# A two-layer hybrid trunk in float32: the turn between experts reordered, weights repacked as contiguous tiles

### What is the reference?

```python
D_MODEL, SEQ, D_FF, N_EXPERTS, TOP_K = 1024, 256, 3584, 8, 2

def moe_swiglu(h, w_router, we1, we3, we2):
    x = h.reshape(T, D)
    top_val, top_idx = lax.top_k((x @ w_router).astype(jnp.float32), TOP_K)
    gates = jax.nn.softmax(top_val, axis=-1)
    ...
    def body(y, inp):
        tok, g, e = inp
        xb = x_pad[tok]
        hid = jax.nn.silu(xb @ we1[e]) * (xb @ we3[e])
        return y.at[tok].add((hid @ we2[e]) * g[:, None].astype(xb.dtype)), None

def reference(x, ...):
    for i in range(DEPTH):
        x = x + hybrid_mixer(rmsnorm(x, g_mix), w_in, b_f, mix_gain, w_out, cos, sin)
        h = rmsnorm(x, ffn_norms[i])
        x = x + (swiglu(h, *ffn_params[i]) if i % 2 == 0 else moe_swiglu(h, *ffn_params[i]))
    return rmsnorm(x, final_norm)
```

### Which lines change?

The gate transposes of an expert write bank 3 instead of bank 2, and the w3 product waits for the hidden rows only. The gather of the next expert is split into two parts, behind tiles 31 and 33. The scatter runs in the format of the weight products, from a high part `y_hi` (ScalarE) and a low part `y_lo` (VectorE) of the result, with a 0/1 matrix; the gate is applied when VectorE adds the block. Three blocks are scattered behind tile 3 and one behind tile 5, and their additions stand before single halves instead of in a row. All weights are laid out beforehand so that each tile is one contiguous block of 1 MB. ScalarE's function tables are loaded by four instructions in set places instead of wherever a function needs one.

```diff
 PASSES = -(-S // CAP)
-SCATTER_BANKS = (1, 3, 4, 5)
-SCATTER, SPREAD = 3, 21
+SCATTER_BANKS = (1, 4, 5, 1)
+LAST_BANKS = (1, 4, 5, 0)
+SCATTER, SCATTER_REST, SPREAD = 3, 5, 21
+GATHER = (31, 33)
...
+EXP_AND_LN, SILU = 6, 18
...
-        gated = work[:, o:o + TT * CAP].rearrange("p (t c) -> p t c", t=TT)
+        chosen = work[:, o:o + TT * CAP].rearrange("p (t c) -> p t c", t=TT)
         o += TT * CAP
-        spread = work[:, o:o + S]
+        expert_rows = work[0:2 * NE, o:o + S]
         o += S
-        y_sb = work[:, o:o + D]
+        spread = in_work("spread", o, [P, S])
+        o += S
+        y_hi = in_work("y_hi", o, [P, D])
+        o += D
...
+
+
+            return bank[2 + t] if tokens == TT else bank[3]
+
         def halves(n):
...
-                if len(src.shape) == 4:
-
-                    shaped = raw[:, n % RAW_SLOTS, :].rearrange("p (k s c) -> p k s c", k=src.shape[1], s=2)
-                    for u in range(2):
-                        sp.dma_start(shaped[:, :, u, :], src[:, :, u, :]).then_inc(tile_in[n % RAW_SLOTS], 16)
-                else:
-                    shaped = raw[:, n % RAW_SLOTS, :].rearrange("p (k c) -> p k c", k=src.shape[1])
-                    sp.dma_start(shaped, src).then_inc(tile_in[n % RAW_SLOTS], 16)
...
+                sp.dma_start(raw[:, n % RAW_SLOTS, :], src).then_inc(tile_in[n % RAW_SLOTS], 16)
...
+                for i in range(MIX_TILES):
+                    load(MIX0[layer] + i, a[f"l{layer}_mix"][i])
...
+                    for j in range(PER_FFN):
+                        load(FFN0[1] + j, a["l1_experts"][j, bass.ds(e, 1), :, :].rearrange("e p c -> (e p) c"),
+                             moe_trip(pass_no, e))
...
+
+            def functions(number):
+
...
+            functions(EXP_AND_LN)
             mixer(0)
             n0 = FFN0[0]
             copy_transposed(2, (2, 3))
             root(2, rstd_x)
+            functions(SILU)
...
+            functions(SILU)
             cut_hi(act, 2 * FFN0[1] + 6)
...
                         hid_hi(TT * NG + hid_before_cut[m], trip, 1)
-                        if hid_before_cut[m] == NG - 1 and not last:
-                            gathered_hi(trip + 1)
+                    if m in HG_BEFORE_CUT and not last:
+                        gathered_hi(trip + 1, (HG_BEFORE_CUT.index(m),))
                     if m in silu_before_cut:
                         silu(silu_before_cut[m], trip, 1)
-                    if m < 2 * PER_FFN + CUT_SLOTS - 1 and not (last and m >= 2 * PER_FFN):
+                    if not (last and m >= 2 * PER_FFN):
                         cut_hi(act, 2 * FFN0[1] + m, trip)
                 act.wait_ge(half_used, 2 * (FFN0[1] + PER_FFN) + per_trip(trip, 2 * PER_FFN))
                 for half in range(2):
-                    act.copy(y_sb[0:CAP, half * 512:(half + 1) * 512], bank[6 + half][0:CAP, :]).then_inc(y_copied, 1)
-                if not last:
-                    cut_hi(act, 2 * (FFN0[1] + PER_FFN) + CUT_SLOTS - 1, trip)
+                    act.copy(y_hi[0:CAP, half * 512:(half + 1) * 512], bank[6 + half][0:CAP, :]).then_inc(y_hi_done, 1)
...
-                def add_scattered(i):
-
-                    for item in range(4):
+                def add_scattered(i, before_gate, items=range(4), banks=SCATTER_BANKS):
+
+                    for item in items:
                         t, half = item // 2, item % 2
                         dve.wait_ge(scatter_done, 4 * i + item + 1)
                         xs = x[:, t, half * 512:(half + 1) * 512]
-                        dve.tensor_tensor(xs, xs, bank[SCATTER_BANKS[item]][:, :], ALU.add).then_inc(scatter_added, 1)
+                        dve.scalar_tensor_tensor(out=xs, in0=bank[banks[item]][:, :], scalar=before_gate[t],
+                                                 in1=xs, op0=ALU.mult, op1=ALU.add).then_inc(scatter_added, 1)
+
+                def y_rest(i):
+
+                    for half in range(2):
+                        cols = slice(half * 512, (half + 1) * 512)
+                        dve.wait_ge(y_hi_done, 2 * i + 3 + half)
+                        dve.tensor_tensor(y_lo[0:CAP, cols], bank[6 + half][0:CAP, :], y_hi[0:CAP, cols].bitcast(F32), ALU.subtract
+                                          ).then_inc(y_done, 1)
                 def expert(e, last):
@@ -1007,23 +1011,26 @@
                     for m in range(CUT_SLOTS, 2 * PER_FFN + CUT_SLOTS):
                         if m in hid_before_cut:
                             hid_lo(TT * NG + hid_before_cut[m], trip, 1)
-                            if hid_before_cut[m] == NG - 1 and not last:
-                                gathered_lo(trip + 1)
+                        if m in HG_BEFORE_CUT and not last:
+                            gathered_lo(trip + 1, (HG_BEFORE_CUT.index(m),))
                         if m in mult_before_cut:
                             hidden(mult_before_cut[m], trip, 1)
-                        if m == 2 * (SCATTER + 1) + CUT_SLOTS:
-                            add_scattered(i)
+                        before_gate = [gate_after[:, t, bass.ds(e, 1)] for t in range(TT)]
+                        if m - 2 * (SCATTER + 1) - CUT_SLOTS in range(3):
+                            add_scattered(i, before_gate, (m - 2 * (SCATTER + 1) - CUT_SLOTS,))
+                        if m == 2 * (SCATTER_REST + 1) + CUT_SLOTS:
+                            add_scattered(i, before_gate, (3,))
                         if m == 2 * SPREAD - CUT_SLOTS:
-                            for t in range(TT):
-                                dve.tensor_scalar(
-                                    gated[:, t, :], pick[:, bass.ds(e, 1), t, :].rearrange("p e c -> p (e c)"),
-                                    gate[:, t, bass.ds(e, 1)], None, ALU.mult).then_inc(gated_ready, 1)
+                            dve.tensor_copy(chosen.rearrange("p t c -> p (t c)"),
+                                            pick[:, bass.ds(e, 1), :, :].rearrange("p e t c -> p (e t c)")
+                                            ).then_inc(chosen_ready, 1)
                         if m == 2 * (SPREAD + 1) + CUT_SLOTS:
                             dve.wait_ge(spread_done, trip + 1)
                             dve.tensor_copy(spread[0:CAP, :], bank[1][0:CAP, 0:S]).then_inc(spread_ready, 1)
                         if not (last and m >= 2 * PER_FFN):
                             cut_lo(dve, 2 * FFN0[1] + m, trip)
+                    y_rest(i)
...
-                            ins = pe.transpose(bank[2 + t][:, c * width:(c + 1) * width],
+                            ins = pe.transpose(turned_hid(t, tokens)[:, c * width:(c + 1) * width],
...
-                        pe.wait_ge(hidT_done, count + tokens * g + per_trip(trip, NG))
+                        pe.wait_ge(hidT_done if tokens == TT else hid_done, count + tokens * g + per_trip(trip, NG))
...
-            def gather(e):
-
-                for half in range(2):
+            def gather(e, which=(0, 1)):
+
+                for half in which:
...
-            def scatter(i):
+            def scatter(i, items=range(4), banks=SCATTER_BANKS):
                 pe.wait_ge(spread_ready, i + 1)
-                pe.wait_ge(y_copied, 2 * i + 2)
-                for item in range(4):
+                pe.wait_ge(y_done, 2 * i + 2)
+                for item in items:
                     t, half = item // 2, item % 2
-                    pe.matmul(bank[SCATTER_BANKS[item]][:, :], spread[0:CAP, t * P:(t + 1) * P],
-                              y_sb[0:CAP, half * 512:(half + 1) * 512], start=True, stop=True).then_inc(scatter_done, 1)
+                    for part in (y_hi, y_lo):
+                        ins = pe.matmul(bank[banks[item]][:, :], spread[0:CAP, t * P:(t + 1) * P],
+                                        part[0:CAP, half * 512:(half + 1) * 512], start=(part is y_hi), stop=(part is y_lo))
+                    ins.then_inc(scatter_done, 1)
             def expert(pass_no, e, last):
                 trip = moe_trip(pass_no, e)
@@ -1323,19 +1333,20 @@
                 def spread_gates():
-                    pe.wait_ge(gated_ready, per_trip(trip, 2) + 2)
+                    pe.wait_ge(chosen_ready, trip + 1)
                     pe.wait_ge(scatter_added, 4 * i + 4)
                     for t in range(TT):
-                        ins = pe.transpose(bank[1][0:CAP, t * P:(t + 1) * P], gated[:, t, :], ident)
+                        ins = pe.transpose(bank[1][0:CAP, t * P:(t + 1) * P], chosen[:, t, :], ident)
                     ins.then_inc(spread_done, 1)
-                def next_gather():
-                    pe.wait_ge(spread_ready, i + 2)
-                    gather(e + 1)
-
-                behind = {SCATTER: lambda: scatter(i), SPREAD: spread_gates}
+                def scatter_rest():
+                    pe.wait_ge(scatter_added, 4 * i + 1)
+                    scatter(i, (3,))
+
```

(130 more changed lines are left out.)

### What does the profiler show before the change?

One profiled execution on the slowest core, in us unless ns is written; L12 is line 12 of the kernel. 1 busy time (PEld: TensorE's weight loads), 2 busy tenths in 40 slices (PEclk: granted clock), 3 DMA queues, 4 the chain that ended last, 5 costly groups with the idle time before them and its releaser, 6 DMA issues.

```text
span 1657.2 us, 21156 instructions
## 1 busy us (share of the span) xinstructions
PE 1567.2 (95%) x7128; PEld 1198.3 (72%) x7128; DVE 1253.3 (76%) x1544; ACT 1057.1 (64%) x1258; POOL 18.8 (1%) x47
## 2 busy tenths in 40 slices
PE   5997999999899779999999999999999999999994
PEld 4776788887777657777777777777777777777772
DVE  5665654544566579889988988988998998998993
ACT  4553444444356347777777777777777777776772
POOL 0010000000001000000000000000000000000000
PEclk9997999999899779999999999999999999999998
DMA  9432555555333139999999999998998998998980
GB/s 324 142 123 64 190 179 179 190 189 178 105 129 109 64 115 332 372 335 330 366 334 332 364 350 322 363 368 301 363 367 300 372 361 301 370 363 305 367 316 28
DMA packets 197585, 437.75 MB, mean 264 GB/s; under 512 B 10132, under 2 KB 26516, under 8 KB 197396
## 3 DMA queue, kind: packets, MB, share of 16 engines
q1 hardware_dynamic: 196516, 433.31, 74.2%
q0 software_dynamic: 1008, 3.67, 0.6%
HBM read 435.91 MB, written 1.05 MB: 264 GB/s over the span
## 4 chain that ended last, share of the span: by engine, by line
PE 84%; DVE 7%; issue 4%; ACT 3%; DMA 1%; DVEq 0%; ACTq 0%; SPq 0%
PE bank L1070 26%; PE bank L1072 25%; PE bank L1071 25%; DVE w_lo L330 2%; PE bank L1306 2%; PE bank L1233 1%; ACT w_hi L325 1%; DVE x_res L1001 1%; DVE hid L776 1%; PE bank L1316 1%; PE bank L1167 1%; PE bank L1154 1%; PE bank L1153 1%; DMA const<-in_const 1%; PE bank L1056 1%
## 5 line engine op out<-in xcount | busy, mean ns | idle before, releaser
L330 DVE TENSOR_TENSOR w_lo<-raw,w_hi 128x1024 fp32r<-128x1024 f32 x820 | 989.6, 1223 | 242.2 <-ACT w_hi L325 228.2
L325 ACT CAST w_hi<-raw 128x1024 fp32r<-128x1024 f32 x820 | 854.5, 1051 | 399.2 <-PE bank L1072 395.7
L1070 PE MATMUL bank<-w_hi,hT_hi 128*112 128x512 f32 (+1 forms) x1376 | 560.7, 408 | 10.8 <-DVE hidT_lo L906 3.6
L1072 PE MATMUL bank<-w_hi,hT_lo 128*112 128x512 f32 (+1 forms) x1376 | 544.6, 396 | 0.0
L1071 PE MATMUL bank<-w_lo,hT_hi 128*112 128x512 f32 (+1 forms) x1376 | 544.1, 395 | 0.0
L1070 PEld LDWEIGHTS bank<-w_hi,hT_hi 128*112 128x112 f32 (+1 forms) x1376 | 248.4, 181 | 99.1 <-issue 17.5
L1072 PEld LDWEIGHTS bank<-w_hi,hT_lo 128*112 128x112 f32 (+1 forms) x1376 | 247.9, 180 | 72.7
L1071 PEld LDWEIGHTS bank<-w_lo,hT_hi 128*112 128x112 f32 (+1 forms) x1376 | 248.8, 181 | 66.9 <-issue 2.0
L1070 PE MATMUL bank<-w_hi,hidT_hi 128*112 128x512 f32 (+1 forms) x560 | 221.7, 396 | 4.1 <-DVE hidT_lo L906 4.1
L1072 PE MATMUL bank<-w_hi,hidT_lo 128*112 128x512 f32 (+1 forms) x560 | 221.5, 396 | 0.0
L1071 PE MATMUL bank<-w_lo,hidT_hi 128*112 128x512 f32 (+1 forms) x560 | 220.8, 394 | 0.0
(11 more groups left out here) (172 smaller groups left out, 758.9 us busy)
## 6 DMA issues: line engine op xcount, KB each, us to landing
raw<-in_l_we SPq DMA_DIRECT2D x336, 1024.0 KB, 5.2
raw<-in_l_w SPq DMA_DIRECT2D x42, 1024.0 KB, 5.1
raw<-in_l_w_in SPq DMA_DIRECT2D x32, 512.0 KB, 6.6
raw<-in_l_w_in SPq DMA_DIRECT2D x8, 1024.0 KB, 5.4
raw<-in_l_w_out SPq DMA_DIRECT2D x8, 1024.0 KB, 5.1
const<-in_const SPq DMA_DIRECT2D x1, 1168.5 KB, 9.1
x_res<-in_x SPq DMA_DIRECT2D x1, 1024.0 KB, 5.1
gain<-in_l_norm_mix POOLq DMA_DIRECT2D x2, 512.0 KB, 6.7
```

The costliest lines, as they stand in the source:

```text
L325: act.copy(w_hi[:, m % CUT_SLOTS, :], raw_half(m)).then_inc(hi_done, 1)
L330: dve.tensor_tensor(w_lo[:, m % CUT_SLOTS, :], raw_half(m), w_hi[:, m % CUT_SLOTS, :].bitcast(F32), ALU.subtract).then_inc(cut_done, 1)
L1070: pe.matmul(out, a_hi, hi, start=first, stop=False)
L1072: return pe.matmul(out, a_lo, hi, start=False, stop=last)
```

### What were the times without the change?

| quantity | value |
| --- | --- |
| time, median of 3 runs | 1657.91 us (1657.37 to 1660.15) |
| the profiled execution's own time, and its span | 1658.99 us, 1657.2 us |
| PE (TensorE) busy | 1567.2 us, 95% |
| DVE (VectorE) busy | 1253.3 us, 76% |
| ACT (ScalarE) busy | 1057.1 us, 64% |
| moved by DMA | 437.75 MB, mean 264 GB/s |

### What was expected?

TensorE was taken to set the pace of the eight expert passes. The terms 14 (scatter) + 4 (hole) + 1.3 (end) + 2 (mixers) - 0.7 (low part) gave 21 us, so 1637 us, between 1616 and 1648.

### Faster or slower?

About level: a run takes 0.27% more time than it did.

The changed kernel takes 1662.16 us (median; 1660.12 to 1665.26) against 1657.8 us of the kernel before: a ratio of 1.0027, with a 95% interval of 1.002 to 1.0034. It is slower by a quarter of a per cent, where 1637 us was forecast. The profiled executions have spans of 1657.2 us before and 1658.6 us after.

What follows compares the result with a forecast made beforehand.

Steps and rivals of the forecast that it cites:

- What bounds the experts' stage: From 650 us on, eight passes over one expert's weights: only TensorE's work, or a hole in it, shortens a pass.
- The scatter, 14 us: In nine scatters, eight pieces in the weight products' format take 1.9 us instead of 3.4: 1.5 us each, 14 us.
- The hole of 0.6 us at the w3 product, 4 us: In seven turns, the own bank for gate transposes and spread additions close a TensorE hole: 7 x 0.6, 4 us.
- its rival: In seven turns, delayed weight splits or pace-setting transfers make TensorE wait some 4 us more each, 28 us; chance 0.05 slower.
- 2 us for the mixers: In the mixers, fewer ScalarE table loads may give 2 us, a guess without a row.
- 1.3 us at the end: At the kernel's end, one ScalarE table load between Ln and Exp falls away, giving 1.3 us.
- The low part after the last expert, 0.7 us: After the last expert, VectorE's added subtraction work for the low part shows as a loss of 0.7 us.

### Why was the prediction wrong?

**What bounds the experts' stage: right.** It was said that TensorE sets the pace and that only its work, or a hole in it (a stretch in which it idles), counts. The differences between the variants that could be apportioned are of that kind, but for the clock (below). VectorE's two new subtractions in a turn cost no time there: with all of them in place and the gather back behind tile 39, TensorE is busy 100.0 of 100 us.

**The scatter, 14 us: right.** Eight fp32 pieces took about 3.4 us of TensorE; the eight pieces of high and low part take 1.87 us (1.40 for three blocks, 0.47 for the fourth): 1.6 us in each of nine scatters.

**The hole of 0.6 us at the w3 product, 4 us: right.** It stood in six of the seven turns, as a wait for the low part of the hidden rows. With the own bank for the gate transposes the w3 product no longer waits for that part, and the hole is gone; the additions, spread out by the same change, were not tried apart.

**The step that failed: the gather was taken to cost the same wherever it stands.** The sum had no term for its new place, behind tiles 31 and 33, and gave no reason why that should cost nothing. In the kernel before, the 3.5 us of gather behind tile 39 were work that TensorE had to do anyway, and they lay over a chain of 3.0 us: the last gate transposes, ScalarE's high part, a weight split that VectorE does first, then the low part of the hidden rows. Behind tiles 31 and 33 the gather costs TensorE the same (a turn without the slow clock, 127.83 us, less the hole is 124.8 us, with the gather back it is 124.63) and covers nothing, and the chain, 3.4 us by then, leaves TensorE idle for 3.0 us in each of seven turns. **This is the main cause of the measured result**: with nothing but the gather and its conversions put back, the changed kernel took 1628.95 us instead of 1662.16; with nothing but the split gather and its conversions moved into the kernel before, that one went from 1657.34 (its median beside these runs) to 1687.71 us. With half of the gather put back, and its conversion, the hole was 0.83 us and the time 1637.41 us.

The prediction had the outcome as its rival (some 4 us more in each of seven turns, 28 us; the runs show 4.6 and 32), with a small chance and in the main for other reasons: late weight splits, and transfers that set the pace. The earlier gather did delay the last weight split, as the gathered rows' conversion then stands ahead of it on VectorE, but by 0.4 us only (a chain of 3.42 us instead of 3.04), and from 640 to 1630 us the waits of the changed kernel show none for a transfer. That the rival's figure, about 1665 us, lies near the measured 1662.16 is therefore luck. The outcome could have been read from the kernel before: the gather started at 731.30 us, right behind the transposes, the split that the next product needs ended at 733.96, and that product started at 734.80. Whoever moves the gather sees there that 2.7 us come into the open. The last expert of the kernel before, which has no gather, even showed a hole at that place, of 1.28 us, though no weight split stands in its chain.

**The clock: not thought of.** Behind six of the seven holes eight or so products start 0.43 us apart instead of 0.23. Behind the first hole the granted clock is 0.57 over 4 us: of the levels 1.2 and 2.4 GHz it is the lower for most of that stretch. A turn with it lasts some 1.6 us longer than the one without it (129.2 to 129.7 against 127.83 us), 10 us in all. The Trainium skill, "TensorE: Matmul & The Clock Gate", section "Wait — 56ns, not 53.3ns?", gives 426.7 ns from start to start for matmuls of 512 columns at the lower clock; the trace agrees, with 0.43 us. For the full clock it gives 215.7 ns; here the products start 0.23 us apart, and the measurement decides.

**Table loads and transfers.** The prediction had 2 us for the mixers, a guess, and 1.3 us at the end. The stretch ahead of the experts became 7.2 us shorter, and when the changed kernel was left to load its tables automatically, 4.1 us of that were lost again. The chain of work that ended last then holds five loads of 1.28 us there, all at the Ln and Exp of the norms; in the changed kernel it holds 0.83 us of one. So the guess was too small. The 1.3 us at the end were wrong: from the last scatter to the end it is 23.3 us with set loads and 23.4 without, as VectorE works on the rows for 2.4 us while the load of 1.28 us runs. The Trainium skill, "ScalarE: Activation LUTs", section "Table sets: the hidden batching unit", says that Ln followed by Exp needs one load, as one set holds both; with automatic placement the traces show a load for each of the two lines, seven times each, of 1283 ns. The contiguous tiles made the main queue's packets fewer (60,196 instead of 196,516). No quicker landing is shown: the median from issue to landing of an expert's tile is 4.8 us instead of 5.2, but 6.2 in the changed kernel with automatic loads, which has the same tiles. In the experts' stage ScalarE does not wait for a transfer in either kernel, so a quicker landing had nothing to give there.

**The low part after the last expert, 0.7 us: right.** TensorE's wait for the last scatter grew from 1.25 to 2.09 us.

Taken together, the forecast gains, but for the 1.3 us at the end, exist and were rather too small: with the gather back at its place the rest of the change is worth 28.4 us (1628.95 against 1657.34), where 21 were forecast. Of the 3.0 us that each turn then gains on the kernel before, 1.6 are the scatter and, in six of the seven, 0.6 the small hole; some 0.8 us are not apportioned.

### What carries over to other kernels?

Before a piece of work on the busiest engine is moved, look at what the other engines do while it runs: if the next instruction's operands become ready only during it, it is cover, and moving it costs up to the length of that chain (here 3.0 us of 3.4) although the work itself costs the same (here some 3.5 us in either place). An engine that is busy for 99 of 100 us by the profile shows hardly any holes, but that doesn't say that its order has none to open; compare the time at which each operand is ready with the time at which it is used. A dependent pair on the busiest engine (transposes and the product that reads them) is best kept apart by independent work that is due anyway, and any order that gives it up should be tried alone, since its loss may hide under the gains of the rest.

### What did the runs show of the hardware?

A hole of 3.0 us in TensorE was followed by about 3 us at the lower clock in six of seven cases in the changed kernel, and in four of seven in the kernel before with the gather moved, with holes of equal length; sometimes the slow products begin within half a microsecond, sometimes 1.5 us after work resumes. Holes of 0.83 us (seven) and 1.28 us (one in the last expert of each kernel) had no such tail in the profiled executions. So the price of the same hole varies from turn to turn, and in the changed kernel a turn with one cost between 3 and 5 us more than a turn without a hole.
